# Dealing out a top-score selection, holding back the first weight tiles, and a first norm by tiles

### What is the reference?

```python
def rms_norm(x, w):
    xf = x.astype(jnp.float32)
    y = xf * lax.rsqrt(jnp.mean(xf * xf, axis=-1, keepdims=True) + NORM_EPS)
    return (y * w.astype(jnp.float32)).astype(x.dtype)

# dsa_attention, one block of 128 queries; seq 256, topk = seq // 4 = 64
rel = jax.nn.relu(jnp.einsum('bqhd,bsd->bqhs', qi, k_idx_f))      # 8 index heads of 64
score = jnp.einsum('bqhs,bqh->bqs', rel, wi)
score = jnp.where(causal[None], score, -jnp.inf)
_, sel = lax.top_k(score, topk)
...
logits = jnp.einsum('bqhgd,bqkhd->bqhgk', qb, k_sel).astype(jnp.float32) * scale
logits = jnp.where(valid[:, :, None, None, :], logits, -jnp.inf)
p = jax.nn.softmax(logits, axis=-1).astype(v.dtype)
o = jnp.einsum('bqhgk,bqkhd->bqhgd', p, v_sel)

# hybrid_mixer, for each layer l of the first block, h = rms_norm(x, norm_mix_w[l]), x is 256 x 1024
proj = h @ w_in
(q, k, v, qi, ki, wi, z, xbc, dt_raw, g_attn, g_ssd) = jnp.split(proj, offsets, axis=-1)
a = dsa_attention(q, k, v, qi, ki, wi)
b = mamba2_branch(...)
merged = jax.nn.sigmoid(g_attn) * (a @ w_proj_attn) + jax.nn.sigmoid(g_ssd) * (b @ w_proj_ssd)
return merged @ w_out
```

### What was edited?

Selection: the eight rounds are made by `select(n)`, n rounds at a time: two right after the scores, two after each use of (q, 1), and one after each use of kv. Only the first row tile of (ga, 0) is multiplied before the attention; its second row tile and both of (ga, 1) go into the pipeline, one in every fifth round. Start: the first weight tile is issued when the constants have landed, the other four when x has landed. ScalarE issues two small loads of its own (the conditioning vector and the first norm's weights), and does one Sqrt of a zero early. The first norm is made by `Following`, whose `arrived` makes a diagonal matrix of the inverse norms and whose `ready` turns one row tile into hT by a matmul with it; the second row tile is turned after the first projection's matmuls on the first. The larger tables of small vectors are loaded after that norm has been issued.

```diff
@@ Core
+            self.early = self.sb("early", [P, 3 * KD + 2])
+            self.early_landed = Signal(ctx, nc, "early_landed")
...
     def start_weights(self):
+        if self.early is None:
+            self.fill([None])
+        else:
+            self.first_loads()
+
+    def fill(self, order):
         for i in range(len(self.slots)):
-            self.issue(i)
+            self.issue(i, order[min(i, len(order) - 1)])
+
+    def first_loads(self):
+        zero, root = self.early[:, 3 * KD:3 * KD + 1], self.early[:, 3 * KD + 1:3 * KD + 2]
+        @self.block.vector
+        def _(v):
+            self.mv = self.dve.mark(v.memset(zero, 0.0).then_inc(self.dve.sem, 1))
+        @self.block.scalar
+        def _(act):
+            for dst, src in ((self.early[:, 0:2 * KD], self.A["cols2"][:, PD["c"]:PD["c"] + 2 * KD]),
+                             (self.early[:, 2 * KD:3 * KD], self.A["cols1"][:, PC["norm_mix"]:PC["norm_mix"] + KD])):
+                self.fetched = self.early_landed.mark(act.dma_start(dst, src).then_inc(self.early_landed.sem, 16), 16)
+            for due in self.due(act, self.mv):
+                act.wait_ge(*due)
+            self.act.mark(act.activation(root, zero, ACT.Sqrt).then_inc(self.act.sem, 1))
@@ first_attention
-        K.tokens_later(("q", l, 1), xT, TT, hdeps, qs[1])
-        K.tokens_later(("kv", l), xT, TT, hdeps, use_kv)
+        rounds = iter(range(TOPK // 8))
+        def select(n):
+            for r8 in itertools.islice(rounds, n):
+                for t in range(TT):
...
+        def selecting(use, n):
+            def also(t, bank, mk):
+                m = use(t, bank, mk)
+                select(n)
+                return m
+            return also
+        select(2)
+        K.tokens_later(("q", l, 1), xT, TT, hdeps, selecting(qs[1], 2))
+        K.tokens_later(("kv", l), xT, TT, hdeps, selecting(use_kv, 1))
...
-        K.tokens_out([("ga", l, 0)], xT, TT, hdeps, use_gate(0))
-        for r8 in range(TOPK // 8):
...
+        def gates():
+            for n in range(2):
+                yield from K.tokens_steps(("ga", l, n), xT, TT, hdeps, use_gate(n))
+        beside = gates()
+        next(beside)
+        K.flush()
...
-        pipeline(jobs, 7, K.tokens_steps(("ga", l, 1), xT, TT, hdeps, use_gate(1)), 3)
+        pipeline(jobs, 7, beside, 5)
@@ first_block
+    K.fill(K.pm[:2])
...
-        ada = Modulation(K, ctx, (spread, K.mv), modrows)
+        ada = Modulation(K, ctx, modrows)
...
             if l == 0:
-                with ExitStack() as c2:
-                    w = work_buffers(K, c2)
-                    hdeps = rows_to_hT(K, w, lambda t: x[:, t, :], range(TT), hT, lambda k, t: cols("norm_mix", k),
-                                       None, deps)
-                    K.settle()
-                hready = lambda t: hdeps[2 * t:2 * t + 2]
+                start = Following(K, x, hT, diag, stat, 0, lambda k: K.early[:, 2 * KD + k:2 * KD + k + 1], None,
+                                  lambda: [K.fetched])
+                start.junk = Turn([Buf(acc[:, 0, :])])
+                for t in range(TT):
+                    start.arrived(t, None)
+                hready = start.ready
+                hready(0)
+                second.load(colt)
+                ada.silu_c = conditioning()
```

More of the change, by code:

```diff
@@ L1 @@
+import itertools
 from contextlib import ExitStack
@@ L223, in __init__ @@
             self.eps = self.sb("eps", [P, 1])
+            self.early = self.sb("early", [P, 3 * KD + 2])
+            self.early_landed = Signal(ctx, nc, "early_landed")
         else:
             self.waited, self.names, self.slots = dict(like.waited), like.names, slots
-            self.banks, self.const, self.eps = like.banks, like.const, like.eps
+            self.banks, self.const, self.eps, self.early = like.banks, like.const, like.eps, None
         self.landed = [Signal(ctx, nc, f"{name}weights_landed{i}") for i in range(len(self.slots))]
@@ L955, in first_attention, with _ @@
                 r.free = [last[t]]
-        K.tokens_later(("q", l, 1), xT, TT, hdeps, qs[1])
-        K.tokens_later(("kv", l), xT, TT, hdeps, use_kv)
+        rounds = iter(range(TOPK // 8))
+        def select(n):
+            for r8 in itertools.islice(rounds, n):
+                for t in range(TT):
+                    src = score if r8 == 0 else left
+                    @block.vector
+                    def _(v):
+                        for due in K.due(v, last[t]):
+                            v.wait_ge(*due)
+                        for due in K.due(v, K.dve.mark(v.max(top8[:, t, :], src[:, t, :]).then_inc(K.dve.sem, 1))):
+                            v.wait_ge(*due)
+                        last[t] = K.dve.mark(v.match_replace(left[:, t, :], top8[:, t, :], src[:, t, :], TAKEN).then_inc(K.dve.sem, 1))
+        def selecting(use, n):
[7 more added lines that the diff above has]
+        K.tokens_later(("kv", l), xT, TT, hdeps, selecting(use_kv, 1))
         gm = {}
@@ L1460, with __init__ @@
 class Modulation:
-    def __init__(self, K, ctx, silu_c, modrows):
-        self.K, self.silu_c, self.modrows = K, silu_c, modrows
+    def __init__(self, K, ctx, modrows):
+        self.K, self.modrows = K, modrows
         self.bias = K.sb("adabias", [P, 8, P], ctx=ctx)
@@ L1714, in first_block, with conditioning, _ @@
         rowt = second.rowt
[L1716 to L1734, removed]
-        ada = Modulation(K, ctx, (spread, K.mv), modrows)
+        def conditioning():
+            @block.scalar
+            def _(act):
+                for due in K.due(act, K.fetched):
+                    act.wait_ge(*due)
+                K.ml = K.act.mark(act.activation(silu[:, :], K.early[:, 0:2 * KD], ACT.Silu).then_inc(K.act.sem, 1))
+            @block.vector
+            def _(v):
+                for due in K.due(v, K.ml):
+                    v.wait_ge(*due)
+                K.mv = K.dve.mark(v.tensor_copy(
+                    spread[:, :, :].rearrange("p k (a s) -> p k a s", s=2),
+                    silu[:, :].rearrange("p (k s) -> p k s", s=2).unsqueeze(2).broadcast_to([P, KD, COLS // 2, 2]))
+                    .then_inc(K.dve.sem, 1))
+            return spread, K.mv
+        ada = Modulation(K, ctx, modrows)
         diag, stat = second.diag, second.stat
-        deps = list(xdeps) + K.pm
         for l in range(2):
@@ L2753, in __init__, with load @@
         self.hdeps = {}
+    def load(self, colt):
+        K = self.K
         @K.block.gpsimd
         def _(g):
+            K.move(g, colt[:, :], K.A["cols1"])
             self.loaded = [K.move(g, self.colt[:, :], K.A["cols2"]),
```

### What does the profiler show before the change?

How to read it: one execution, slowest core, us unless ns; L and a number is a source line. 1 busy time by engine, 2 the same in 40 slices (tenths; PEclk the granted TensorE clock), 3 DMA queues, 4 the chain that set the end, 5 groups by cost and what they waited for, 6 DMA issues and landing times. The chain is left out here.

```text
span 3293.1 us, 34215 instructions
## 1 busy us (share of the span) xinstructions
PE 2917.8 (89%) x13974; PEld 1731.0 (53%) x13974; DVE 1055.7 (32%) x2732; ACT 573.3 (17%) x1271; POOL 200.6 (6%) x368
## 2 busy tenths in 40 slices
PE   6799999999799999999999799999929987888884
PEld 3367556864367555874576554454414554333331
DVE  2343343422344332532454422122141243111112
ACT  1222321101221320211253100000000231000000
POOL 0000040000000000000000000000011020000001
PEclk9899999999899999999999799999959987999997
DMA  6246356444136345632121189999954213999995
GB/s 217 78 134 231 128 179 215 144 166 154 56 134 245 117 170 201 217 139 93 59 103 35 52 375 428 428 427 428 422 198 115 83 49 160 422 427 427 427 426 234
DMA packets 183013, 720.05 MB, mean 219 GB/s; under 512 B 15760, under 2 KB 24960, under 8 KB 157760
## 3 DMA queue, kind: packets, MB, share of 16 engines
q1 hardware_dynamic: 163600, 667.51, 51.8%
q0 software_dynamic: 19248, 50.25, 4.8%
HBM read 694.02 MB, written 25.53 MB: 218 GB/s over the span
## 5 line engine op out<-in xcount | busy, mean ns | idle before, releaser
L2283 PE MATMUL bank<-wslot,xgT 128*64 128x512 f32 x1040 | 476.8, 613 | 84.5 <-DMA wslot<-in_moe_w_up 73.0
L489 PE MATMUL bank<-h1T,wslot 128*128 128x256 f32 x2176 | 479.8, 383 | 0.0
L2284 PE MATMUL bank<-wslot,xgT 128*64 128x512 f32 x1040 | 477.7, 614 | 0.0
L489 PEld LDWEIGHTS bank<-h1T,wslot 128*128 128x128 f32 x2176 | 415.7, 192 | 58.8 <-issue 2.0
L2283 PEld LDWEIGHTS bank<-wslot,xgT 128*64 128x64 f32 x1040 | 141.6, 141 | 361.0 <-issue 361.0
L2300 DVE TENSOR_TENSOR hid<-gs,bank 64x512 f32<-64x512 f32 x65 | 67.7, 1042 | 528.8 <-ACT gs L2294 528.8
L2338 PE MATMUL bank<-wslot,aT 128*64 128x512 f32 x1040 | 230.4, 595 | 1.5 <-DVE aT L563 1.5
L2258 PE MATMUL bank<-sel,hT 128*128 128x128 f32 x1600 | 191.8, 281 | 20.6 <-DVE sel L2237 20.6
L2258 PEld LDWEIGHTS bank<-sel,hT 128*128 128x128 f32 x1600 | 185.5, 196 | 46.0 <-issue 25.1
L440 PE MATMUL bank<-wslot,h1T 128*128 128x512 f32 (+1 forms) x384 | 146.7, 540 | 2.1 <-DVE hT L1011 1.1
L2284 PEld LDWEIGHTS bank<-wslot,xgT 128*64 128x64 f32 x1040 | 141.5, 141 | 12.3 <-issue 12.3
(11 more groups left out here) (371 smaller groups left out, 3526.8 us busy)
## 6 DMA issues: line engine op xcount, KB each, us to landing
wslot<-in_moe_w_gate SPq DMA_DIRECT2D x65, 2048.0 KB, 16.9
wslot<-in_moe_w_up SPq DMA_DIRECT2D x65, 2048.0 KB, 12.4
wslot<-in_moe_w_down SPq DMA_DIRECT2D x65, 2048.0 KB, 13.6
wslot<-in_w_in SPq DMA_DIRECT2D x36, 2048.0 KB, 9.0
wslot<-in_w_ada SPq DMA_DIRECT2D x24, 2048.0 KB, 8.6
wslot<-in_ffn_w_up SPq DMA_DIRECT2D x20, 2048.0 KB, 9.2
y_rows<-yo POOLq DMA_DIRECT2D x130, 128.0 KB, 7.6
wslot<-in_w_proj_ssd SPq DMA_DIRECT2D x8, 2048.0 KB, 8.0
```

The costliest lines, as they stand in the source:

```text
L489: ins = pe.matmul(b.t[:, 0:width], w[:, k, j * P:(j + 1) * P], xT(k), start=(k == 0), stop=(k == kc - 1))
L2283: pe.matmul(bk.t[other, :], xt.t[:, k, mine], wg[:, k, :], start=(k == 0), stop=(k == KD - 1))
L2284: ins = pe.matmul(bk.t[mine, :], xt.t[:, k, mine], wu[:, k, :], start=(k == 0), stop=(k == KD - 1))
```

### What were the times without the change?

| What | Before |
|---|---|
| median of three runs | 3297.72 us (3295.68 to 3299.3) |
| profiled execution: time, span | 3295.08 us, 3293.1 us |
| busy share: TensorE, VectorE, ScalarE, GpSimd | 89%, 32%, 17%, 6% |
| DMA over the span | 720.05 MB, mean 219 GB/s |
| constants: size, issue to landing | 1186.0 KB, 8.3 us |
| x: size, issue to landing | 1024.0 KB, 11.6 us |
| first 2048.0 KB weight tiles (6 of them), median to landing | 15.2 us |
| 2048.0 KB tiles of w_in over the whole program, median to landing | 9.0 us |

### What did the forecast say?

TensorE was taken to bound the first block almost everywhere, so its idle time counts: 18 us at the start plus 24 for both layers make 42 us, giving 3256 us, with a range of 3247 to 3268.

### Faster or slower?

The edit saved 1.2% of the run time.

The changed kernel takes 3256.68 us (median of four runs, 3251.91 to 3261.8) against 3296.7 us for the kernel before in the same comparison: a ratio of 0.9882, 95% interval 0.987 to 0.9895, or 34.6 to 42.9 us less. The profiled run after is the slowest of its four: a span of 3260.0 us, 33.1 less than the span before.

The account below looks back on a forecast made before the run.

Parts of the forecast that it names:

- 18 us at the start: Program start: first projection begins near 15.5 us instead of 33.61, a gain of 18 us.
- 12 us in each of the two layers: Ahead of each layer's logits: TensorE waits about 3 us instead of 15; 12 us per layer, 24 for both.
- the first projection at 15.5 us: Program start: constants and x, norm and turning, and first weight tile let the first projection begin near 15.5 us.
- the 400 counted on: Program start: constants and x, 2.2 MB, alone at roughly 400 GB/s, should land near 8.5 us.
- Norm and turning of one tile: Program start, after x lands: norm and turning of one row tile take about 5 us.
- the held-back first tile land last: Program start: first weight tile, issued when the constants are in, needs about 7 us more.
- about 3 us of waiting would stay: Each layer, after the first gate tile: TensorE waits about 3 us, instead of 15, for last round and mask.
- the ropes ahead of each transposition end in time: Each layer, with seven of eight selection rounds dealt where VectorE was idle: ropes still end before their transpositions.
- the 1.8 us to be given back: Gate matmuls behind the selection: the slow clock goes (15 took 8.36 us, 32 took 13.90), giving back 1.8 us.
- The 1.8 us taken off: Each layer's attention: first jobs without a gate tile beside them and one more ScalarE table change cost 1.8 us.
- Nothing later absorbs it: Stages after the start and selections: they merely start earlier, so the whole 42 us is kept.
- The rival, softmax chains left bare by gate tiles five rounds apart: Attention: about 2.1 us bare in each of 32 jobs, costing 67 us, ending near 3319; slower by over 0.2%: 0.02.

### Why was the prediction right?

The forecast was 3256 us in a range of 3247 to 3268, from 18 us at the start and 12 us in each of the two layers; measured were 3256.68 us, 40.0 us less than before. The total and the causes were right. Some of the terms were mis-sized, and part of the closeness is luck: by the traces the sum is 36.4 us (13.6 at the start and twice 11.4, below), which lies inside the interval of 34.6 to 42.9 us. In two traces of the changed kernel the lead at layer 1's first product with oT was 31.2 and 37.4 us, and runs of the changed kernel alone lie between 3251.91 and 3262.8 us.

**The main cause** is idle time of TensorE taken away in two places. Ahead of the logits of each layer its wait for the top-score selection fell from 14.88 us to 2.89, with a new wait of 1.90 us ahead of it, and at the start its first projection began at 17.20 us instead of 33.61. With the selection alone the kernel took 3276.06 us, with the start alone 3274.6 us, against 3293.08 us before: 17.0 and 18.5 us, together 35.5. Whether the whole is worth more than this sum is open: it was timed at 40.0 us once and at 35.6 by the ratio the second time, with an interval of 30.0 to 40.8.

**The start: right mechanism, 18 us forecast, about 14 us kept.** The forecast put the first projection at 15.5 us; it began at 17.20. x landed near 10 us, not 8.5: between 2 and 10 us the transfers reached 332 GB/s, not the 400 counted on. Norm and turning of one tile took 7.1 us (10.06 to 17.20), not 5. Most of that miss is the turning: from the first of its 16 products to the projection it took 5.09 us (12.11 to 17.20), with 3.78 us for the products, where the second row tile later took 3.40 us, with 1.95 for the same products. The 16.4 us of that start come from three things: x lands 3.9 us earlier, since with all weight tiles issued at once the first projection begins at 21.06; the norm no longer stands behind the SiLU of the conditioning vector, whose load was issued last of the small tables, 8.0 us (21.97 against 13.93 in that same kernel); and the way from the norm to the projection is 4.5 us shorter (11.64 against 7.14 us). The last two are read from the traces; no run took them apart. The forecast left out that the second row tile's turning, done ahead of the projection before, now stands between its two products: 3.40 us. At the first index score the lead was 13.6 us, on average, and the single traces differ by up to 2.1 us (70.03 and 70.63 us with the old start; 57.36, 55.66, 57.76, 55.64 and 57.15 with the new one and held-back tiles).

**The weight tile was not the limit.** The forecast had the held-back first tile land last, at 15.5 us. It was issued at 7.26 and landed 8.7 us later, at 16.0; hT ended the last wait, at 17.20, so a hold of 6.5 us cost TensorE nothing.

**The selection: 12 us forecast for each layer, 11.4 measured.** From the first index score to the first product with oT a layer took 105.7 us with the old selection (four stretches in two kernels, 104.65 to 106.48) and 94.3 us with the change's (eight stretches, 92.72 to 96.80). The forecast that about 3 us of waiting would stay was right for the last round and the mask (2.89 us). The forecast also had the ropes ahead of each transposition end in time, and there it missed a second pause: the ropes of the last key tile come after the first gate tile's product, behind its sigmoid in ScalarE's order, and TensorE waits 1.90 us for them. A part of layer 1's gain is not the selection's: the product behind its index scores took 15.67 us before and with either half of the change alone, and 13.97 us in the five traces that had both. These 1.7 us are not explained. In layer 0 the same product took 13.97 us in every trace.

**The clock: the 1.8 us to be given back did not come.** The forecast was that without the long wait the gate's matmuls would run at full clock. TensorE's busy time in the stretch was 83.8 us on average before and 83.4 after. The short pauses still went with a lower granted clock (0.71 in layer 0 over the stretch with both): after the waits of 1.90 and 2.89 us the next gate tile took 8.13 us, and a later one, after the small matmuls of the attention jobs, 8.22, against 7.03 at full clock. In the eight layers traced with the change's selection and gates the first took 7.66 to 8.89 us, against 9.21 to 9.41 behind the wait of 14.88, and the later one 7.03 in five and 8.22 to 8.40 in three. With the gate left where it was (both row tiles of its first half ahead of the attention, those of the second half in every third round), busy time was 81.5 us, 2.3 less than before. The Trainium skill, "TensorE: Matmul & The Clock Gate", section "HAM oscillation — how this bites in real kernels", describes a clock that falls again in each wait between short groups of products. The rows of the dealt-in tiles agree in kind: the tile that followed the two waits took 8.13 us instead of 7.03.

**The gate's new place: right in sign.** The 1.8 us taken off for the first jobs without a gate tile and for more table changes stand for something real, but larger: with both row tiles of the first half ahead of the attention, a layer's stretch took 91.4 us on average (90.03 to 92.11) instead of 94.3. Of these 2.9 us, 1.0 is idle time (10.86 to 11.15 against 9.83 to 10.11) and 1.9 busy time of the same work, which varies: 81.86 to 85.94 against 80.20 to 82.00. In whole times this is not settled: on one chip the two kernels took 3255.11 and 3252.51 us, with overlapping intervals.

**Nothing later absorbs it: right.** With the start alone the lead was 14.4 us at the first index score, 13.8 at layer 0's first product with oT and 16.8 at the start of the experts in the second block, so it was kept through 1,800 us. In two traces of the changed kernel it went from 31.2 us at layer 1's first product with oT to 29.5 at the experts, and from 37.4 to 37.1. The lead does wander by some microseconds: between the first product with oT of layer 0 and the index scores of layer 1 the seven other traces took between 641 and 648 us, against 644.3 before. In one trace, with the gate left where it was, it fell from 41.3 to 31.6 us between layer 1's first product with oT and the experts: TensorE was busy for 912 us there instead of 902 before, with the same work, at a granted clock of 0.96 instead of 0.97. What makes the granted clock differ from run to run was not found. The rival, softmax chains left bare by gate tiles five rounds apart, which would have cost 67 us, did not happen: TensorE's idle time in the stretch halved, from 21.9 to 11.0 us.

### What carries over to other kernels?

A serial chain on an engine that is otherwise idle costs the bottleneck engine its length, here 14.88 us, only because of where it stands in program order: dealt out between uses that the engine waits for anyway, here eight rounds of 1.7 us, all but its tail disappears. At a program's start, look at what stands ahead of a first norm on its engine, which small transfers that waits for, and in what order everything is issued, before making the computation faster; 12 of the 16 us came from waits. When moving filler work into a pipeline, leave the piece that covers the last dependent chain where it is (by the traces 1.0 us of idle time for each layer), and price the granted clock behind every pause that stays.

### What did the runs show of the hardware?

- Two short waits, 1.90 and 2.89 us with a product of 0.44 us between them, were followed by slow matmuls: the granted clock in the window from 99.20 to 107.10 us was 0.71, and the next gate tile ran at 0.86. With both row tiles of the first gate half ahead of the attention only the wait of 2.89 us stands there, and the tile behind it took 8.73, 7.03, 8.39 and 8.06 us in four layers. Where the granted clock is under 1.00 as a mean, it is a mixture of its two levels, 1.2 and 2.4 GHz.

```profile
99.20:107.10 7.90, 2.76 (x12) 2.22 (x12) 5.70 (x22) 3.85 (x9) 0.00 (x0) 0.71 0.00 0
107.14:115.20 8.06, 8.06 (x18) 3.53 (x18) 0.00 (x0) 1.74 (x4) 0.00 (x0) 0.86 0.00 0
```

- The constants and x, 2.2 MB, took until 10.06 us with no weight tile beside them up to 7.26 and one behind that, and until 13.93 us beside five weight tiles of 2 MB issued from 0.76 on: the weight tiles beside them cost the smaller transfers 3.9 us.
- The first 16 products at the start took 8.79 us in one execution of the changed kernel and 7.11 us in another, although both began at the same time (17.20 and 17.15 us) and TensorE did the same ahead of them. In the slow one the first products followed each other at 0.86 us and the later ones at 0.43, half speed and full, while the profile's granted clock reads 1.00 over both: at the start of a trace the durations tell the clock better than that column. So 1.7 us at the start can differ between executions of one kernel; what decides it was not found. The second execution's line:

```profile
17.15 7.11 PE L423 MATMUL bank<-wslot,h1T 128*128 128x512 f32 x16 [1.31 <-DVE h1T L1740]
```
